# Taking the down bias out of a mixture-of-experts loop, and joining two narrow index projections into one of 72 columns

**Profile.** How to read it: one execution, slowest core, us unless ns; L and a number is a source line. 1 busy time by engine, 2 the same in 40 slices (tenths; PEclk the granted TensorE clock), 3 DMA queues, 4 the chain that set the end, 5 groups by cost and what they waited for, 6 DMA issues and landing times.

```text
span 1543.2 us, 21477 instructions
## 1 busy us (share of the span) xinstructions
PE 1466.5 (95%) x7052; PEld 1159.5 (75%) x7052; DVE 1245.7 (81%) x1117; ACT 1066.2 (69%) x1126; POOL 368.7 (24%) x261
## 2 busy tenths in 40 slices
PE   3999997998899999999999999999999999999993
PEld 1757873457688888888888888888888888888883
DVE  0476757146799998999999999999999999999994
ACT  4442337345677888887777777888877778778873
POOL 1000000301022333222332222332222332222331
PEclk9999998998899999999999999999999999999997
DMA  9556620234799999999999999999999999999984
GB/s 328 185 164 218 219 93 14 75 118 185 283 355 370 380 367 375 357 370 369 369 371 369 365 376 372 370 378 369 356 374 364 379 371 356 372 368 372 379 337 127
DMA packets 97522, 475.21 MB, mean 308 GB/s; under 512 B 26176, under 2 KB 36392, under 8 KB 45264
## 3 DMA queue, kind: packets, MB, share of 16 engines
q1 hardware_dynamic: 85120, 451.45, 75.8%
q0 software_dynamic: 12368, 23.31, 5.5%
HBM read 468.10 MB, written 23.67 MB: 319 GB/s over the span
## 4 chain that ended last, share of the span: by engine, by line
PE 90%; ACT 3%; DMA 3%; DVE 2%; issue 1%; SPq 0%; POOL 0%; POOLq 0%; DVEq 0%; ACTq 0%
PE bank L1479 16%; PE bank L1480 15%; PE bank L1481 15%; PE bank L1503 7%; PE bank L1502 7%; PE bank L1501 7%; PE bank L1326 4%; PE bank L1137 3%; PE bank L1138 3%; PE bank L1139 3%; PE bank L1460 2%; PE bank L1452 2%; PE bank L1094 1%; PE bank L1491 1%; PE bank L1287 1%
## 5 line engine op out<-in xcount | busy, mean ns | idle before, releaser
L1653 DVE TENSOR_TENSOR e_lo<-ring,e_hi 128x2048 fp32r<-128x2048 f32 x384 | 868.1, 2288 | 72.3 <-ACT e_hi L761 70.4
L761 ACT ACTIVATE e_hi<-ring 128x2048 fp32r<-128x2048 f32 x384 | 727.4, 1919 | 223.4 <-PE bank L1481 221.9
L1479 PE MATMUL bank<-e_hi,x_hi 128*128 128x512 f32 x1024 | 405.0, 396 | 2.7 <-DVE e_lo L1653 2.7
L1480 PE MATMUL bank<-e_lo,x_hi 128*128 128x512 f32 x1024 | 401.3, 392 | 0.0
L1481 PE MATMUL bank<-e_hi,x_lo 128*128 128x512 f32 x1024 | 400.4, 391 | 0.0
L1479 PEld LDWEIGHTS bank<-e_hi,x_hi 128*128 128x128 f32 x1024 | 193.4, 189 | 50.4 <-DVE e_lo L1653 10.0
L1481 PEld LDWEIGHTS bank<-e_hi,x_lo 128*128 128x128 f32 x1024 | 193.3, 189 | 41.1
L1480 PEld LDWEIGHTS bank<-e_lo,x_hi 128*128 128x128 f32 x1024 | 193.4, 189 | 39.1
L1501 PE MATMUL bank<-e_hi,act_hi 128*128 128x512 f32 x496 | 199.1, 401 | 0.0
L1503 PE MATMUL bank<-e_hi,act_lo 128*128 128x512 f32 x496 | 193.3, 390 | 0.0
L1502 PE MATMUL bank<-e_lo,act_hi 128*128 128x512 f32 x496 | 193.2, 390 | 0.0
(11 more groups left out here) (250 smaller groups left out, 1586.7 us busy)
## 6 DMA issues: line engine op xcount, KB each, us to landing
ring<-in_w_gu SPq DMA_DIRECT2D x256, 1024.0 KB, 8.8
ring<-in_w_down SPq DMA_DIRECT2D x128, 1024.0 KB, 7.1
ring<-in_ada_w SPq DMA_DIRECT2D x24, 1024.0 KB, 9.0
ring<-in_w_in SPq DMA_DIRECT2D x9, 1024.0 KB, 7.0
ring<-in_w_o SPq DMA_DIRECT2D x4, 1024.0 KB, 6.2
ring<-in_w_in SPq DMA_DIRECT2D x10, 256.0 KB, 6.2
xs<-in_x SPq DMA_DIRECT2D x4, 512.0 KB, 5.3
xn_rows<-area POOLq DMA_DIRECT2D x4, 512.0 KB, 3.7
```

The costliest lines, as they stand in the source:

```text
L761: return nc.scalar.activation(dst, src, ACT.Copy, scale=scale)
L1479: pe.matmul(bank[b][:], x_hi[:, c, :], hi, start=False, stop=False)
L1480: pe.matmul(bank[b][:], x_hi[:, c, :], lo, start=False, stop=False)
L1653: tt(e_lo[c % PARTS][:], raw(period.raw_slot(c)), e_hi[:, c % PARTS, :].bitcast(F32), ALU.subtract).then_inc(lo_ready, 1)
```

**Old kernel.**

| what | us |
|---|---|
| median of three runs (lowest, highest) | 1544.55 (1544.12, 1546.25) |
| the profiled execution, its own time | 1545.09 |
| span of that execution, first to last instruction | 1543.2 |
| PE, DVE, ACT, POOL busy in the span | 1466.5, 1245.7, 1066.2, 368.7 |
| mean granted TensorE clock (share of full) | 0.979 |

**Task.**

```python
proj = h @ w_in                       # ..., iq (8 heads of 64), ik (64), iw (8)
rel = einsum('bqhe,bse->bqhs', iq, ik)          # every index head uses the same keys
score = einsum('bqhs,bqh->bqs', relu(rel), iw * scale)   # picks 128 keys for each query
...
top_vals, top_idx = top_k(h2 @ router_w + router_b, 4)   # 32 experts, 4 for each token
gates = softmax(top_vals)
# for each expert e, over the tokens sent to it:
gu = x @ w_gu[e] + b_gu[e]
y_e = ((up + 1) * glu(gate)) @ w_down[e] + b_down[e]
out = rms_norm(x2 + g2 * sum over the 4 experts of (gate_e * y_e)) * final_g
```

**Modification.** Down bias: the bf16 parts of `b_down`, their loads in each round and the two matmuls in each down product go; the first real matmul of a product now starts the accumulation. POOL loads `b_down` once, as four blocks of 32 experts by 256 columns under one another, and multiplies it by g2 before its first gather. DVE turns the 0/1 rows of chosen experts into a gate matrix of 32 columns for each tile, repeats it four times across, and after the loop PE turns it, ACT copies it, and PE sums gate matrix times `b_down` for the four tiles, 16 matmuls of 32 rows by 256 columns, into eight banks. When a tile of summed rows is back, DVE adds the bias sums to it ahead of ACT's square.

Index keys and weights: one load and one pass of 72 columns (`KEY_COLS`). ACT copies the 64 key rows and the 8 weight rows out of the bank, and issues a transfer from SBUF to SBUF that writes the key rows to partitions 64 to 127 too. PE waits for it before the index scores. All later passes move by one bank in their turn; the first pass no longer waits with `free`, but for the affine vectors.

The core of the diff:

```diff
+KEY_COLS = HD + IH
...
+def parts_through(h):
+    return max(h, 1)
...
         g2_row = view(9216, D)
         fg_row = view(10240, D)
-        bias_g, bias_d = view(14336, 256).bitcast(BF16), view(14592, 512).bitcast(BF16)
+        bias_g = view(14336, 256).bitcast(BF16)
+        b_down_cols = view(14592, 256)
+        gate_t = view(13312, T, P)
         ones_b = view(15104, P // 2).bitcast(BF16)
...
         def w_half(h):
 
-            if h < 2:
-                return wcols(LOAD_W[0], 136)[:, :, 128 * h:128 + 8 * h]
+            if h == 0:
+                return wcols(LOAD_W[0], KEY_COLS)
             return wcols(LOAD_W[h // 2])[:, :, (h % 2) * P:(h % 2 + 1) * P]
 
         def split_half(parts, h):
-            width = 8 if h == 1 else P
+            width = KEY_COLS if h == 0 else P
             return parts[:, h % AHEAD, 0:KD * width].rearrange("p (k n) -> p k n", k=KD)
 
...
                 if i == 0:
-                    d = wcols(n, 136)
-                    sp.dma_start(d[:, :, 0:64], win[:, :, 2816:2880]).then_inc(key_in, 16)
-                    sp.dma_start(d[:, :, 64:128], win[:, :, 2816:2880]).then_inc(key_in, 16)
-                    load(n, d[:, :, 128:136], win[:, :, 2880:2888])
+                    load(n, wcols(n, KEY_COLS), win[:, :, 2816:2888])
...
-            def down_bias(e):
-
-                for g in range(4):
-                    sp.dma_start(bias_d[0:3, 256 * g:256 * g + 256], bias_d_dram[g, e, :, :]).then_inc(d_rows_in, 16)
...
-                    if c == 6:
-                        down_bias(e_before)
...
-            done(nc.gpsimd.memset(bias_d, 0.0))
-            pool.wait_ge(bias_in, 16 * 8)
-            done(nc.gpsimd.tensor_scalar(b_raw[64:128, 0:512], b_raw[64:128, 0:512], 1.0, None, ALU.add))
+            for g in range(4):
+                pool.dma_start(b_down_cols[32 * g:32 * g + 32, :],
+                               b_down[:, 256 * g:256 * g + 256]).then_inc(b_down_in, 16)
+            pool.wait_ge(bias_in, 16 * 4)
+            done(nc.gpsimd.tensor_scalar(b_raw[64:128, :], b_raw[64:128, :], 1.0, None, ALU.add))
             for j in range(3):
                 done(nc.gpsimd.tensor_copy(b_part[:, j, :], b_raw))
                 if j < 2:
                     done(nc.gpsimd.tensor_tensor(b_raw, b_raw, b_part[:, j, :], ALU.subtract))
-            pool.dma_start(bias_g_dram.rearrange("g e j n -> (g e) j n"), b_part[:, :, 0:512]).then_inc(bias_stored, 16)
-            pool.dma_start(bias_d_dram.rearrange("g e j n -> (g e) j n"), b_part[:, :, 512:768]).then_inc(bias_stored, 16)
+            pool.dma_start(bias_g_dram.rearrange("g e j n -> (g e) j n"), b_part).then_inc(bias_stored, 16)
 
             done(nc.gpsimd.memset(xg, 0.0))
             nc.gpsimd.memset(zeros, 0.0).then_inc(zeros_ready, 1)
...
+            pool.wait_ge(b_down_in, 64)
+            pool.wait_ge(last_rows_in, 32)
+            for g in range(4):
+                rows = slice(32 * g, 32 * g + 32)
+                nc.gpsimd.tensor_tensor(b_down_cols[rows, :], b_down_cols[rows, :], g2_row[rows, 256 * g:256 * g + 256],
+                                        ALU.mult).then_inc(b_down_ready, 1)
+                pool.wait_ge(b_down_ready, g + 1)
...
-            w_hi_part(1)
...
-            take(A_IK, ikT)
+            a.wait_ge(act_full, A_IK + 1)
+            copy(ikT[0:HD, :], abank(A_IK)[0:HD, :]).then_inc(key_copied, 1)
+            copy(iwT, abank(A_IK)[HD:KEY_COLS, :]).then_inc(act_taken, 1)
+            a.wait_ge(key_copied, 1)
+            a.dma_start(ikT[HD:P, :], ikT[0:HD, :]).then_inc(key_doubled, 16)
             w_hi_part(4)
-            take(A_IW, iwT, 1.0, abank(A_IW)[0:IH, :])
...
+            a.wait_ge(gate_t_full, 1)
+            copy(gate_t, bank[6].rearrange("p (t n) -> p t n", t=T)).then_inc(gate_t_ready, 1)
             nc.scalar.activation(nmax[:, 0, 0:1], epsc[:], ACT.Sqrt)
             for t in range(T):
-                a.wait_ge(y_in[t], 16)
+                a.wait_ge(bias_added, t + 1)
...
-                pe.wait_ge(w_lo_ready, h + 1)
-                free(j)
+                pe.wait_ge(w_lo_ready, parts_through(h))
+                if h == 0:
+                    pe.wait_ge(affine_ready, 1)
+                else:
...
-            by_feature(A_IK, 0)
-            by_feature(A_IW, 1, IH)
+            by_feature(A_IK, 0, KEY_COLS)
             for m in range(4):
                 by_feature(A_IQ + m, 2 + m)
             free(A_IT)
-            pe.wait_ge(act_taken, A_IW + 1)
+            pe.wait_ge(act_taken, A_IK + 1)
             for t in range(T):
-                mm = pe.transpose(abank(A_IT)[:, t * IH:(t + 1) * IH], iwT[:, t * P:(t + 1) * P], ident[0:IH, 0:IH])
+                mm = pe.transpose(abank(A_IT)[:, t * IH:(t + 1) * IH], iwT[:, t * P:(t + 1) * P],
+                                  ident[HD:KEY_COLS, HD:KEY_COLS])
             mm.then_inc(act_full, 1)
             pe.wait_ge(act_taken, A_IQ + 4)
+            pe.wait_ge(key_doubled, 16)
             for n in range(3 * IH):
...
 
             def down(period, c0, between=None):
                 i = period.i
-                pe.wait_ge(d_rows_in, i * 64)
                 pe.wait_ge(y_ready, i)
-                for q in range(2):
-                    pe.matmul(bank[4 + q][:], ones_b, bias_d[:, q * 512:q * 512 + 512], start=True, stop=False)
                 pe.wait_ge(alo_ready, i * 2)
...
-                            pe.matmul(bank[4 + q][:], act_hi[:, kk, :], hi, start=False, stop=False)
+                            pe.matmul(bank[4 + q][:], act_hi[:, kk, :], hi, start=(kk == 0), stop=False)
...
             def last_down():
                 period = Later(E)
-                pe.wait_ge(d_rows_in, E * 64)
-                for q in range(2):
-                    pe.matmul(bank[q][:], ones_b, bias_d[:, q * 512:q * 512 + 512], start=True, stop=False)
                 pe.wait_ge(alo_ready, 2 * E)
...
+            pe.wait_ge(gate_4_ready, 1)
+            for t in range(T):
+                mm = pe.transpose(bank[6][:, t * P:(t + 1) * P], hot_rows[:, t * P:(t + 1) * P], ident[:])
+            mm.then_inc(gate_t_full, 1)
+            pe.wait_ge(gate_t_ready, 1)
+            pe.wait_ge(b_down_ready, 4)
+            pe.wait_ge(rows_left, 1)
+
+            def bias_sums(t, groups):
+
+                for g in groups:
+                    rows, b = slice(32 * g, 32 * g + 32), BIAS_BANKS[t] + g // 2
+                    mm = pe.matmul(bank[b][:, (g % 2) * 256:(g % 2) * 256 + 256], gate_t[rows, t, :],
+                                   b_down_cols[rows, :], start=True, stop=True)
+                return mm
+
+            bias_sums(0, (0, 2)).then_inc(bias_half_full, 1)
+            bias_sums(1, (1, 3)).then_inc(bias_half_full, 1)
+            pe.wait_ge(bias_half_full, 2)
+            bias_sums(0, (1, 3)).then_inc(bias_sum_full, 1)
+            bias_sums(1, (0, 2)).then_inc(bias_sum_full, 1)
+            bias_sums(2, (0, 2)).then_inc(bias_half_full, 1)
+            bias_sums(3, (1, 3)).then_inc(bias_half_full, 1)
+            pe.wait_ge(bias_half_full, 4)
+            bias_sums(2, (1, 3)).then_inc(bias_sum_full, 1)
+            bias_sums(3, (0, 2)).then_inc(bias_sum_full, 1)
+
...
             for k in range(KD):
-                if k == 2:
-                    w_lo_part(1)
...
+            v.wait_ge(gates_ready, 1)
+            done(tt(hot, hot, gates.rearrange("p t k -> p (t k)").unsqueeze(2).broadcast_to((P, T * K, E)), ALU.mult))
+            for t in range(T):
+                done(nc.vector.tensor_reduce(gate_of[:, t, :], hot[:, t * K:(t + 1) * K, :].rearrange("p k e -> p e k"),
+                                             AX.X, ALU.add))
+            for t in range(T):
+                o = nc.vector.tensor_copy(gate_4[:, t, :, :], gate_of[:, t, :].unsqueeze(1).broadcast_to((P, 4, E)))
+            o.then_inc(gate_4_ready, 1)
...
+            def add_bias(t):
+
+                v.wait_ge(y_in[t], 16)
+                v.wait_ge(bias_sum_full, t + 1)
+                at = 512 * BIAS_BANKS[t]
+                tt(xs[:, t, :], xs[:, t, :], banks[:, at:at + 1024], ALU.add).then_inc(bias_added, 1)
+
+            nc.vector.memset(flag[:], 0.0).then_inc(rows_left, 1)
+            add_bias(0)
             for t in range(T):
+                if t + 1 < T:
+                    add_bias(t + 1)
+                v.wait_ge(bias_added, t + 1)
                 final(t)
```

More of the change, by code:

```diff
@@ L61 @@
 A_IK = A_HT + KD
-A_IW = A_IK + 1
-A_IQ = A_IW + 1
+A_IQ = A_IK + 1
 A_IT = A_IQ + 4
@@ L148, in build @@
         iw = view(9728, T, IH)
-        iwT = view(16672, S)[0:IH, :]
+        iwT = view(16672, S)[HD:KEY_COLS, :]
         avT = view(7168, S)
@@ L260, in build @@
         routes = sb("routes", [P, 1736])
+        hot_rows = routes[:, 0:512]
         hot = routes[:, 0:512].rearrange("p (n e) -> p n e", e=E)
+        gate_of = routes[:, 640:768].rearrange("p (t e) -> p t e", e=E)
+        gate_4 = routes[:, 0:512].rearrange("p (t g e) -> p t g e", t=T, g=4)
```

(25 more changed lines are left out.)

17 lines of the change are left out of this document (8 added, 9 removed).

**Forecast.** PE (TensorE) was taken to bound the kernel. Front 6.5 plus loop 10.9, less up-bias waits 1.2 and tail 3.9, gave 12.3 us saved: 1532.3 us, forecast range 1529.5 to 1535 (0.67), wider range 1528.5 to 1540 (0.8).

**Effect.** The edit saved 0.8% of the run time.

| what | before | after |
|---|---|---|
| median of the runs (lowest, highest), us | 1544.67 (1544.12, 1546.25) | 1532.42 (1531.66, 1534.48) |
| span of the profiled execution, us | 1543.2 | 1530.5 |
| mean granted TensorE clock | 0.979 | 0.979 |

The ratio is 0.992, with an interval from 0.991 to 0.993: 12.25 us faster, where 12.3 were forecast. The chance of 0.89 for faster was on the right side. Single terms were off by up to 1.5 us and cancelled, so the rest of this document looks at the terms.

A forecast was written before the change was run, and what follows sets the result against it.

The forecast's parts named there:

- What bounds the kernel: Whole kernel: PE holds 90% of the chain; in the expert loop a dropped matmul changes the end one for one.
- The front, 6.5: Index projections: one joint pass lets the first query start at 47.3 instead of 53.89 us, limited by DVE's low part.
- The rival by which this gain gets lost: Front: its gain does not reach the end because something is not tied to PE; 1538.8 us, chance 0.07.
- The loop, 10.9: Expert loop: dropping two bf16 matmuls saves 0.35 us in each of 30 experts plus 0.44 in the next to last product.
- 0.66 - 0.31 = 0.35: Loop, per expert: pair's start to second down matmul, 0.66 us, less one step from transposes to a down matmul, 0.31.
- The up bias, 1.2: Loop: earlier need makes some experts wait for up-bias rows loaded from HBM, taken as 0.04 us per expert, 1.2 us.
- The two rivals built on it: Loop: up-bias waits eat its gain, 1541.5 us, chance 0.12; or transfers bind it and it ends slower, 1549, chance 0.04.
- The slower loop: Expert loop: becomes bound by transfers, PE waiting for the up bias in every expert; 1549 us, chance 0.04.
- Before the loop, nothing: Before the loop: added POOL work and at most 4.3 us of DVE work fit in idle time, so nothing counted.
- The last pair, nothing: Last down product: its dropped matmul pair gains nothing, since the write-out waits for the gate gather.
- The tail, 3.9: After the last expert: PE's bias sums are covered, DVE's adds of them to each tile are not; costs 3.9 us.
- The sum: Whole kernel: front and loop gains less up-bias waits and tail cost give 12.3 us, so 1532.3 us.

The follow-up runs named there:

- run 2: Changed kernel with two bf16 matmuls of ones by zeros put back ahead of each down product but the last: 1540.57 us, ratio 0.9975.
- run 3: Changed kernel with four small loads per expert and PE's wait for them put back, their data unused: 1531.42 us, ratio 0.9917.
- run 1: Kernel before the change with only the joint 72-column index projection added, down bias still in the loop: 1537.86 us, ratio 0.9955.
- run 9: The changed kernel again, unaltered, measured beside later runs on one chip: 1531.50 us, ratio 0.9911.
- run 4: Changed kernel with the up-bias loads issued after the third weight chunk of a round instead of the fifth: 1528.53 us, ratio 0.9892.
- run 8: Changed kernel with the up-bias loads issued after the sixth weight chunk instead of the fifth: 1568.97 us in one execution.
- run 6: Changed kernel without DVE's bias adds in the tail, so the down bias is missing from the output: 1529.03 us, ratio 0.9889.
- run 5: Changed kernel whose tail has PE add each tile to the open bias sums by identity matmuls, without DVE's adds: 1531.43 us, ratio 0.9903.
- run 11: Changed kernel with up bias after the third chunk, PE adding the tiles, and 18 zero matmuls between bias sums and first tile: 1527.79 us, ratio 0.9893.

**Why the prediction was right, step by step.**

*What bounds the kernel.* Right. PE sets the loop; putting the pair back gave back 10.3 us of it in the trace and 8.1 to 9.2 in the medians (run 2), putting the loads back gave back 0.6 in the trace and nothing in the medians (run 3).

*The front, 6.5.* Right in size and mechanism: from DVE's first low part the first query came 6.45 earlier, here and in run 1, run 1 by itself gained 6.5, and the limit was the low part that DVE makes, as argued (0.4 us of PE's weight load went to it). That the query came at 47.20, next to the 47.3 forecast, took 0.24 us of an earlier start as well. (53.89 less 47.3 is 6.6; the prediction wrote 6.5, and by its own figures the tail costs 4.0, not 3.9. Neither changes anything.) The rival by which this gain gets lost falls with that. The 7.01 of the table is not sharper than this: the first clip stands between 387.9 and 391.8 in the traces that have the joint projection.

*The loop, 10.9.* The mechanism was right; the term "0.66 - 0.31 = 0.35" was too small. An expert saves 0.40, and 30 of these and the 0.44 of the next to last product make 12.4, which is the table's 10.41 and the 2.0 lost to waits. Both numbers of the term hold again in the traces of the changed kernel and of run 2, from the first matmul behind the transposes to the second down matmul (775.82 to 776.13 is 0.31; 780.27 to 780.93 is 0.66). What it left out is the step into that stretch: behind the same eight transposes the bf16 pair starts after 0.87 us and a down matmul after 0.79 (within 0.01 in all the experts read, 30 and 27 of them). I had taken the cost of leaving transposes to be the same "either way". Together that is 0.43, of which the period keeps 0.40; where the other 0.03 goes, these rows don't show. The Trainium skill's spacing of N / 2.4 GHz plus 2.5 ns (TensorE: Matmul & The Clock Gate, "Wait — 56ns, not 53.3ns?") would make the pair an estimated 0.43, nearer to the 0.40 than my 0.35; but it knows nothing of the steps next to transposes, which are where the rows put the difference.

*The up bias, 1.2.* The mechanism was right and the size was low: seven experts wait and the periods lose 2.0 us, 1.5 in run 9, where I took 0.04 for each of 30. Run 4 shows that it is this wait alone: issued two chunks earlier, it is gone, and the loop gains 1.93. The two rivals built on it took the landing for fixed or growing. Run 8 shows that it is shorter behind a round in which PE stood (5.9 to 6.6 us against 7.7 to 8.8), and there 2.7 us more of delay cost 1.2 a round. The slower loop did not come: PE waited for no weight load, and the DMA share stayed at 0.96.

*Before the loop, nothing.* Right: 2.95 us of DVE work under a wait of which 1.22 is left.

*The last pair, nothing.* Right: the last write-out still waits for the gate gather. The stretch got 1.07 longer, but so it did in run 1 without that edit.

*The tail, 3.9.* Right: 3.74, with the order, the gap ahead of the first root (0.36, forecast 0.3) and DVE as the last engine as worked out; from the end of the last write-out (1505.46) to DVE's last end (1528.0) it is 22.6 us, forecast 22.8. Run 6 puts 2.6 to 3.4 on the adds; what is missing to 3.74 fits the third tile that came late there.

*The sum.* In place of 6.5 + 10.9 - 1.2 - 3.9 = 12.3 stand 6.45 + 12.4 - 2.0 - 3.74 = 13.1. Differences between executions ahead of the loop (0.6 more) and at the gate gather (1.1 less) make 12.7 of it in the trace; the medians have 12.25. The loop's term, 1.5 too low, was made up for by the up bias, 0.8 too low, and by the gate gather: the exact hit owes something to luck.

**What to carry to other kernels.**

When one engine fills a loop, a small instruction that goes is worth the distance between its neighbours before, less their distance after; count the step into it as well as the step out of it. A shorter period can make a load with a thin margin late, so look for loads that are issued late for no reason and issue them earlier in the same edit. And before work is moved to PE in a tail, look at PE's granted clock there: here it was half, and an add that looked cheaper cost three times that of DVE. Take its price from a matmul of the same shape, too.

**What the runs showed of the hardware.**

- Behind the same eight transposes a bf16 matmul started 0.08 us later than a float32 one (0.87 against 0.79 us from the start of the transposes).
- In run 5 PE was granted 0.50 of its clock in the bias sums, through the 5.5 us behind them in which it did nothing, and for the next 3.8 us of work; with matmuls of zeros in that gap (run 11) it was granted 1.00 at the same place.
- At 0.50, sixteen float32 matmuls of 32 rows by 256 columns took 4.8 us in run 5, and two of 128 rows by 512 columns 3.8.
- The landing of a load of 3 KB behind loads of 1 MB took 9.3 to 9.7 us where it was waited for in the changed kernel, and 5.9 to 8.8 us in run 8, where it was issued one chunk later; the short ones, 5.9 to 6.6, came behind rounds that waiting had stretched to 36.5 us or more.
